# Second mixer of a two-block kernel: the lower halves of the weight panels move from VectorE to GpSimd

## The edit

GpSimd's loop runs over all 264 panels, and VectorE's `panel_lower` goes with all its calls. Nothing else is moved.

```diff
-            with pool.Fori(0, R_P // RING) as i:
+            assert N_PANELS % RING == 0
+            with pool.Fori(0, N_PANELS // RING) as i:
                 for s in range(RING):
                     pool.wait_ge(hi_ready[s], i + 1)
                     for q in range(PIECES):
...
-            def panel_lower(p):
-                if R_P <= p < N_PANELS:
-                    q = p % RING
-                    dve.wait_ge(hi_ready[q], p // RING + 1)
-                    dve.tensor_tensor(w_lo[:, q, :], raw[:, q, :], w_hi[:, q, :].bitcast(F32),
-                                      ALU.subtract).then_inc(lo_ready[q], 1)
-
...
                     if i == MH - 1 and js[0] < 6:
-                        if js[0] == 0:
-                            panel_lower(M_DP[i] + 3)
                         for j in js:
                             scaled_lower(3, j, col("ln_g_2", 8 + j))
-                            if j in (1, 3):
-                                panel_lower(M_DP[i] + 4 + j // 2)
...
-                        panel_lower(M_DP[i] + 6)
...
-                panel_lower(R_XP[i] + c + 3)
...
-                panel_lower(R_GP[i][c] + 3)
...
             def r_add(i, e):
                 add_x(e, R_OP[i] + e // 2, R_OT[i] + e)
-                if e % 2:
-                    panel_lower(R_OP[i] + e // 2 + 3)
...
-                    panel_lower(R_OP[i - 1] + 4)
```

## What the kernel has to compute

```python
def rglru_mixer(u, w_in, conv_w, conv_b, w_a, b_a, w_x, b_x, lam, w_out):
    proj = u @ w_in                                   # 1024 -> 2 * 1536
    xr, g = jnp.split(proj, [R_WIDTH], axis=-1)
    xc = causal_dwconv(xr, conv_w, conv_b)
    xb = xc.reshape(bsz, s, R_BLOCKS, R_BS)
    r = jax.nn.sigmoid(jnp.einsum('bsnc,ncd->bsnd', xb, w_a).reshape(bsz, s, R_WIDTH) + b_a)
    ig = jax.nn.sigmoid(jnp.einsum('bsnc,ncd->bsnd', xb, w_x).reshape(bsz, s, R_WIDTH) + b_x)
    log_a = -LRU_C * r.astype(jnp.float32) * jax.nn.softplus(-lam.astype(jnp.float32))
    a = jnp.exp(log_a)
    bt = jnp.sqrt(-jnp.expm1(2.0 * log_a)) * (ig * xc).astype(jnp.float32)
    hs = linear_scan(a, bt).astype(u.dtype)
    y = hs * jax.nn.silu(g)
    return y @ w_out                                  # 1536 -> 1024, then x = x + y and a last rmsnorm
```

## Baseline

| | |
|---|---|
| time, median of 3 runs | 1650.09 us (1649.12 to 1650.73) |
| the profiled execution: its own time, and its span | 1651.29 us, 1649.6 us |
| busy over the span | PE 98%, PEld 81%, DVE 51%, ACT 50%, POOL 43% |
| 1410 to 1590 us (180 us) | PE 180.0 us, DVE 141.4 us, ACT 111.5 us, POOL 0 |
| 1397 to 1400 us | PE busy 3.00 us, granted clock 0.58 |
| 1632 to 1650 us (the end) | PE busy 8.69 us, DVE 7.97 us |

### Profiler output for the unedited kernel

The page is one execution under the profiler, slowest core; times in us unless marked ns, Lnnn a source line. Parts: engine busy times, 40 slices in busy tenths (PEclk is TensorE's granted clock), DMA queues, the critical chain, the costliest instruction groups (busy, mean ns, idle before and its releaser), DMA issues.

```text
span 1649.6 us, 21586 instructions
## 1 busy us (share of the span) xinstructions
PE 1618.3 (98%) x7677; PEld 1341.6 (81%) x7677; DVE 835.2 (51%) x1273; ACT 828.0 (50%) x1106; POOL 709.2 (43%) x934
## 2 busy tenths in 40 slices
PE   7999999999999999999999999999999999999997
PEld 6888888888888888888887788888888887888885
DVE  3566666632114212111245858357347458679676
ACT  6467777753234423232346645345345455754774
POOL 7453333346666555555465635635635632000000
PEclk9999999999999999999999999999999999999999
DMA  7231221123333333333333222422322413232311
GB/s 207 77 86 55 64 76 57 45 70 109 90 114 92 101 98 94 102 90 102 97 94 89 73 68 77 115 55 81 112 61 78 114 60 87 86 92 74 104 58 61
DMA packets 251096, 142.95 MB, mean 87 GB/s; under 512 B 6161, under 2 KB 249618, under 8 KB 251026
## 3 DMA queue, kind: packets, MB, share of 16 engines
q1 hardware_dynamic: 251026, 142.00, 29.9%
HBM read 139.89 MB, written 2.10 MB: 86 GB/s over the span
## 4 chain that ended last, share of the span: by engine, by line
PE 70%; DVE 6%; ACT 2%; issue 1%; DMA 0%; SPq 0%; DVEq 0%; ACTq 0%
PE bank L803 18%; PE bank L804 18%; PE bank L811 18%; PE bank L794 2%; PE bank L795 2%; PE bank L796 2%; PE bank L1128 1%; PE bank L1111 1%; PE bank L1110 1%; PE bank L1109 1%; DVE xT L2157 1%; DVE w_lo L2457 1%; PE bank L1254 1%; PE bank L1256 1%; PE bank L1255 1%
## 5 line engine op out<-in xcount | busy, mean ns | idle before, releaser
L774 POOL TENSOR_TENSOR w_lo<-raw,w_hi 128x256 fp32r<-128x256 f32 x896 | 698.2, 811 | 662.0 <-ACT w_hi L1342 661.5
L1342 ACT ACTIVATE w_hi<-raw 128x1024 fp32r<-128x1024 f32 x264 | 277.4, 1055 | 498.2 <-PE bank L811 452.2
L803 PE MATMUL bank<-h_hi,w_hi 128*128 128x512 f32 x1252 | 497.0, 397 | 0.0
L804 PE MATMUL bank<-h_lo,w_hi 128*128 128x512 f32 x1252 | 487.8, 390 | 0.0
L811 PE MATMUL bank<-h_hi,w_lo 128*128 128x512 f32 x1252 | 309.8, 389 | 0.0
L803 PEld LDWEIGHTS bank<-h_hi,w_hi 128*128 128x128 f32 x1252 | 235.1, 188 | 54.0 <-issue 6.0
L804 PEld LDWEIGHTS bank<-h_lo,w_hi 128*128 128x128 f32 x1252 | 235.2, 188 | 52.0 <-issue 4.1
L811 PEld LDWEIGHTS bank<-h_hi,w_lo 128*128 128x128 f32 x1252 | 235.0, 188 | 49.2 <-issue 0.5
L2157 DVE TENSOR_TENSOR xT<-xT,bank 128x512 f32<-128x512 f32 x103 | 68.2, 685 | 202.8 <-PE bank L811 157.0
L2182 DVE SCALAR_TENSOR_TENSOR fr<-bank,rstd 128x512 f32<-128x512 f32 x32 | 22.1, 692 | 132.5 <-PE bank L811 126.9
L803 PE MATMUL bank<-f_hi,w_hi 128*128 128x512 f32 x224 | 87.1, 389 | 0.0
(11 more groups left out here) (431 smaller groups left out, 2679.9 us busy)
## 6 DMA issues: line engine op xcount, KB each, us to landing
raw<-in_w_ff SPq DMA_DIRECT2D x64, 512.0 KB, 4.0
raw<-in_w_in SPq DMA_DIRECT2D x56, 512.0 KB, 3.8
raw<-in_m_w_in SPq DMA_DIRECT2D x48, 512.0 KB, 4.0
raw<-in_r_w_in SPq DMA_DIRECT2D x24, 512.0 KB, 3.8
raw<-in_m_w_out SPq DMA_DIRECT2D x16, 512.0 KB, 3.4
raw<-in_r_w_out SPq DMA_DIRECT2D x16, 384.0 KB, 3.2
raw<-in_w_up_b SPq DMA_DIRECT2D x8, 512.0 KB, 4.1
raw<-in_w_out SPq DMA_DIRECT2D x8, 512.0 KB, 4.1
```

The lines of the kernel that those rows point to most:

```text
L774: ins = pool.tensor_tensor(w_lo[:, s, part], raw[:, s, part], w_hi[:, s, part].bitcast(F32), ALU.subtract)
L803: pe.matmul(dst, w_hi[:, s, c], hi[:, k, :], start=(k == 0), stop=False)
L804: pe.matmul(dst, w_hi[:, s, c], lo[:, k, :], start=False, stop=False)
L1342: act.activation(w_hi[:, p % RING, :], raw[:, p % RING, :], ACT.Copy).then_inc(hi_ready[p % RING], 1)
```

## Measured

The kernel now needs 0.52% more time.

The kernel takes 1658.22 us (1657.5 to 1659.02, five runs) against 1649.17 us before in the same comparison: a ratio of 1.0052, with a 95% interval of 1.0041 to 1.0063. It is slower, where faster was forecast.

The account below looks back on a forecast made before the run. TensorE was taken to bound the kernel where the change acts. Gains of 1.1 us (start), 0.6 us (clock) and 3.0 us (end) summed to 4.7 us, giving 1645.4 us, range 1643.0 to 1648.8 us.

Parts of the forecast that it names:

- those three stops: Second mixer: TensorE's waits for VectorE's add into xT, 1.9, 1.2 and 1.8 us, taken to hold the gain.
- GpSimd's 160 pieces: Lower halves moved to GpSimd, idle after 1373 us: 0.740 us each, 2.96 us a panel.
- Hidden behind matmuls: From 1385 to 1640 us, all VectorE work except the adds behind three TensorE waits was taken to cost nothing.
- The first stop: Second mixer's first products: TensorE's 1.9 us wait shrinks by about 1.1 us as VectorE's adds move up.
- the slow clock: After the wait at the mixer's start: granted clock 0.58 for 3 us, some 1.9 us lost, 0.6 us counted as gain.
- The stops near the end: Near the second mixer's end: TensorE's waits of 1.2 and 1.8 us both vanish, gaining 3.0 us.
- The rival: Lower halves late at 2.96 us a panel: 0.2 us wait in each of 40 panels, 1653.4 us; slower: chance 0.09.

## Afterwards

### Why the prediction was wrong

**The main cause.** While GpSimd subtracts one SBUF tile from another, VectorE's instructions with two SBUF tensors take longer, and in the second mixer that lengthening is worth more than the subtractions that VectorE got rid of. The change made the kernel 0.52% slower (1658.22 against 1649.17 us). With GpSimd only writing zeros as the lower halves, 2.9 us a panel, the same program took 1644.89 us; with GpSimd's reads put on idle tiles and the lower halves released earlier, it took 1657.2 us. So the reads beside VectorE make the difference of 12 to 13 us between a gain and a loss: one convolution step took 752 ns in the mean without them and 1012 to 1076 ns with them. Within the changed kernel the two kinds stand side by side: of 48 plain 128 x 512 products and subtractions of two SBUF tensors in the second mixer, the 22 that met a GpSimd subtraction took 0.99 us in the mean, the 26 others 0.68 us and none above 0.69.

**The step that failed.** The prediction said that "almost all of the 48.7 us lies off the path, so the gain is what those three stops hold", the stops of TensorE at the mixer's start (1.9 us) and near its end (1.2 and 1.8 us). It priced GpSimd's 160 pieces as work on an idle engine, and left VectorE's remaining instructions at their old durations. They grew by 31.6 us (VectorE's busy time fell by 17.1 us where 48.7 us were taken away), and VectorE fell behind TensorE at places where no stop had been. "Hidden behind matmuls" had been read off a list of waits, and a list of waits doesn't tell the margin: at the first block products it was 0.3 us before the change.

**What the trace of before had shown.** The first mixer ran with GpSimd's subtractions beside it up to 1374 us. From that timeline, VectorE and GpSimd, start us, duration us:

```profile
1366.40 1.11 DVE L2414 TENSOR_TENSOR og<-og,skz 128x512 f32<-128x512 f32 x1
...
1372.36 1.11 DVE L2414 TENSOR_TENSOR og<-og,skz 128x512 f32<-128x512 f32 x1
...
1376.52 0.69 DVE L2414 TENSOR_TENSOR og<-og,skz 128x512 f32<-128x512 f32 x1
```

```profile
1363.93 4.17 POOL L774 TENSOR_TENSOR w_lo<-raw,w_hi 128x256 fp32r<-128x256 f32 x4 [1.49 <-ACT w_hi L1342]
1369.37 4.70 POOL L774 TENSOR_TENSOR w_lo<-raw,w_hi 128x256 fp32r<-128x256 f32 x4 [1.26 <-ACT w_hi L1342]
```

The same instruction takes 1.11 us where it falls in GpSimd's pieces and 0.69 us once they have ended; and GpSimd's four pieces take 4.17 and 4.70 us there, where the prediction counted 4 x 0.740 = 2.96. The add into `xT`, 0.685 us in either place, tells nothing, since one of its tensors is in PSUM.

**Where it cost.** In the first group TensorE's block products wait for the second lower half of the convolution. Before the change it was ready at 1424.43 us, 0.3 us ahead of the first block product, which followed the matmul before it without a stop (from VectorE's and TensorE's timelines):

```profile
1423.74 0.69 DVE L2516 TENSOR_TENSOR rc_lo<-rc,rc_hi 128x512 fp32r<-128x512 f32 x1
...
1424.72 0.39 PE L1254 MATMUL bank<-rc_hi,gw_hi 128*128 128x512 f32 x1
```

From the start of `xr` to the start of that lower half VectorE took 12.52 us before (1411.22 to 1423.74) and 15.07 us after (1410.63 to 1425.70). After the change, with the product then starting at 1426.48 us, right after the last line:

```profile
1410.63 0.69 DVE L2488 TENSOR_TENSOR xr<-bank,rstd 128x512 f32<-128x512 f32 x1 [4.61 <-ACT rstd L1361]
1412.35 2.41 DVE L2497 SCALAR_TENSOR_TENSOR rc<-xr,cols,rc 128x512 f32<-128x512 f32 x2 [1.03 <-ACT rc L1788]
1414.80 1.11 DVE L2499 SCALAR_TENSOR_TENSOR rc<-xr,cols,rc 128x512 f32<-128x512 f32 x1
...
1417.47 2.14 DVE L2497 SCALAR_TENSOR_TENSOR rc<-xr,cols,rc 128x512 f32<-128x512 f32 x2 [0.95 <-ACT rc L1788]
...
1420.68 1.22 DVE L2504 TENSOR_TENSOR rc_lo<-rc,rc_hi 128x512 fp32r<-128x512 f32 x1
...
1425.70 0.69 DVE L2504 TENSOR_TENSOR rc_lo<-rc,rc_hi 128x512 fp32r<-128x512 f32 x1
```

Three subtractions, 3.4 us, are gone. But they had stood where VectorE now waits for ScalarE's first tap, 1.03 + 0.95 + 0.95 = 2.9 us, so they were almost free; and the two convolutions and the first lower half that fell beside GpSimd's pieces lengthened by 1.25 + 0.97 + 0.54 = 2.8 us. With GpSimd only writing, the same stretch took 12.33 us, and TensorE didn't stop. So the gain here without the lengthening is 0.2 us for three subtractions; this wait keeps the gain small, and the lengthening makes the loss.

**What held.** The first stop went as forecast: the adds moved up, the stop fell from 1.93 to 0.33 us, and the slow clock of the stretch behind it (0.58 from 1397 to 1400 us) was 1.00 after; only 10 us later came the new stop of 1.75 us. The stops near the end, 1.2 and 1.8 us, were expected to vanish; with GpSimd reading they were 0.9 and 2.8 us, with GpSimd only writing 0.45 us was left in all. So the forecast of 1645.4 us is close to what taking the subtractions off VectorE gives without the contention, 1644.89 us. The terms were less exact than their sum: in that run the start gave back 1.5 us of stop and all of what the slow clock had cost, 1.7 us by the windows where the prediction read 1.9 (1.1 us of stop and 0.6 us of clock were counted), and the end 2.5 us (3.0 were counted).

**The rival.** The way to the slow side that the prediction named, lower halves too late, is not what happened: they came 4.4 us in the mean behind ScalarE's copy, where VectorE had made them 7.4 us behind it; held back by three writes of zeros, 3.3 us behind it, they cost nothing; and with the lower halves released 1.5 us behind it, but GpSimd's reads kept, the kernel took 1657.2 us, nearly what it takes without that.

### What to carry to other kernels

An idle GpSimd is not free to a busy VectorE: before work with SBUF inputs is moved there, compare one VectorE instruction with two SBUF tensors in a stretch where GpSimd reads SBUF and in one where it doesn't, and price at the longer duration the part of VectorE's remaining work that has two SBUF tensors and will run beside those reads (here not all of it: single instructions grew by up to 80%, the groups by 17 to 40% in the mean). Here the contention showed as longer instructions, not as a wait, so it stood in the mean of a group and in no list of waits; where a tensor was in PSUM it didn't show. A stop that no list of waits shows before may be a few tenths of a us away, so look up by how much the engine is ahead. And ask what an instruction stands in front of: one that fills a wait for another engine gives almost nothing back when it goes.

### What the runs showed of the hardware

- GpSimd subtracting beside VectorE lengthened VectorE's 128 x 512 products from 0.69 us to as much as 1.24 us, and GpSimd's 128 x 256 pieces from 0.74 us to as much as 1.66 us; GpSimd's writes of zeros, 2.9 us a panel, left the same products at 0.69 us.
- The cost isn't in proportion to the work moved: the same 160 pieces put beside a VectorE that kept its 40 subtractions took the kernel from 1650.07 to 1685.43 us, and one stop of TensorE alone, at the block products, lasted 8.3 us:

```profile
PE bank L1267 <- issue: 14.5, 3, 8.3
```

- A stop of TensorE was not always followed by a slower clock: after 2.19 us the granted clock was 0.79 for 5 us, after 2.75 us 0.66, but after 1.75 us, at 1404 us, it stayed at 1.00 from 1405 to 1410 us, and after 2.04 us at 1.00 from 1590 to 1600 us. Nor did the length of the stop decide it: in the run with GpSimd's reads on idle tiles it was 0.66 for 5 us after a stop of 1.92 us and 1.00 after one of 2.61 us.
